# Forward-state decay on GpSimd, state and value copies on ScalarE, and adaLN weights loaded behind the twelfth x tile

## The chip, the cores and the metric

The kernel runs on all eight cores of one Trainium2 chip; each core computes one batch element of eight, on its own, with no traffic between cores. The metric is the device time of the slowest core, in microseconds. Every engine of a core (TensorE, here PE; VectorE, DVE; ScalarE, ACT; GpSimd, POOL; SyncE, SP) executes its own list of instructions strictly in order, and an instruction waits at the head of its list until the semaphores that it needs have been raised. DMA transfers are issued from the lists of SP and POOL.

## The reference, cut to what matters

One layer of a hybrid backbone over 2048 latent tokens and 256 context tokens of width 1024. Every step below is computed by the kernel.

```python
mod = silu(c) @ w_ada + b_ada                 # six vectors: shift, scale, gate for each half
h   = modulate(rmsnorm(x), sh_a, sc_a)        # the same weights for the context tokens
u   = h @ w_in                                # -> qk, v, o, gates of the mLSTM; q, k, v of the attention
q, k = silu(dwconv(qk))                       # centred conv of width 3
# mLSTM, 4 heads x 128, both directions, state C (128 x 128 per head) carried over chunks:
C = a * C + k.T @ (w * v)                     # forget decay a, chunk by chunk
hid = (q k^T * decay) v + q C                 # normalised by max(|den|, exp(-m))
y_m = rmsnorm(hid) * gain * sigmoid(o)
# windowed attention, 8 query heads, 2 kv heads, |i-j| <= 128, all context keys, a sink logit
x = x + g_a * (concat(y_m, y_a) @ w_out)
x = x + g_f * conv_glu(modulate(rmsnorm(x), sh_f, sc_f))     # width 2816
out = rmsnorm(x) * final_norm
```

## The kernel before, in words

**A planner writes the order.** The program is a set of Python generators ("streams"). Each yields a request that names an engine, the tiles it needs, PSUM banks, ring buffers, a condition (`when`) and a margin (`slack`). Class KB keeps an estimated free time for each engine and an estimated ready time for each tile; `run` takes, again and again, the request that can start earliest and lets its generator put its instructions on the engine's list. So the lists are fixed when the program is built; on the chip only semaphores act. `when` holds a request back in the plan and adds no wait on the chip. `dma` (L202 to L222, the issue at L210) models a transfer: a queue is free at `dma_free`, moves 110 KB/us on SP and 210 on POOL until 50 us of planned time and 300 after it, and the tile is ready 2.0 us later.

**First stretch (to about 205 us).** SP loads sixteen x tiles and two context tiles (512 KB each) through a ring of three buffers, in the order x0 to x9, the two context tiles, x10 to x15 (`sp_loads`, `load_x`); ACT squares (L574) and scales (L618) each, POOL computes the power between the two (L578, L579), PE transposes (L645), ACT and DVE write the modulated tokens to hxT. `norm_tile` sets the dictionary `x_of` when a load is planned. POOL loads weights: eight 1 MB pieces of w_ada for the first two vectors (`wada`), wkvg, wqa, eight wq blocks, then `ada_rest`: sixteen quarters of the other four vectors (`adst`, read as 1 MB of f32, written as 512 KB of bf16) through two buffers. `ada_quarter` (L941 to L949) takes a buffer, issues the load, and asks PE for sixteen small matmuls (`fm_mm`, L685) with a margin of 3.0; DVE adds the bias (L689), and after that the buffer is handed on. The buffers lie where q of heads 2 and 3 is written, so the last ten conv pieces wait for all sixteen quarters. `kvg_tile` and `qa_tile` compute the attention's k, v, gates and q (L720), apply the rotation and send q and k through DMA transposes on SP (`ya<-qrb`, `kaT<-krb`). `conv_piece` does q and k of the mLSTM (L901, L906, L910, L922 and L925/L926 or L929).

**Second stretch (about 205 to 400 us).** `proj_v` (L1076 to L1086) makes the mLSTM values of eighteen tiles, one PE group of eight matmuls each and a copy from PSUM to V1 on DVE (L1083); `proj_o` the output gate. `attn_slot` does one block of keys for one tile of queries (PE L1235, ACT exp L1240, for 30 of 78 a mask on DVE L1245), `attn_fin` closes a tile (PE L1264). The forward chain of states, `chain_step` (L1179 to L1193), has nineteen steps in the list CH, two for the backward start and seventeen forward: POOL weights v (L1129), PE multiplies (L1142), `state_add` (L1147) adds the PSUM pair to the f32 state on DVE (L1149) and multiplies it by the decay (L1155), both on DVE here, and DVE copies the state as bf16 to `c0` (L1191, sixteen times) or `Cbf` (L1193, once). `state_add` takes an engine for the decay; the backward chain later already calls it with "pool", and copies its state on ACT (L1417). When the values are done, the first four blocks of w_out are loaded, when the output gates are done the other four; `scale_wout` multiplies each by the gate g_a (L1304), blocks 0, 2, 4, 6 on DVE and 1, 3, 5, 7 on POOL.

**Third stretch (about 370 to 550 us).** The backward pass over the tiles (`back_vw`, `back_kt`, `back_step`, `mlstm_tile`), the output projection (`out_tile`), the second norm. It starts when the forward chain is complete and all output gates are done (`m_ready`).

**Last stretch (to the end).** The channel mixer, with PE busy all the time: up projections (L720) and down projections (L1738).

## Time and profile before

| | us |
|---|---|
| three runs | 1102.88, 1004.25, 1097.25 |
| their median | 1097.25 |
| the profiled execution | 995.61 |
| its span, slowest core | 994.1 |
| spans of the eight cores | 983.7 to 994.1 |

The profile is that of the slowest core. Per engine it gives busy time; the windows give it per stretch of time, together with the clock that TensorE was granted (1.00 is 2.4 GHz, 0.50 is 1.2 GHz) and the mean busy share of the sixteen DMA engines. "Idle before" is the time an engine stood still ahead of an instruction, with what ended that wait. In a group line, `pp` is PSUM, and buffer numbers are left out.

### The profile page before, as it was taken

How to read it: one execution, taken by the hardware profiler on the slowest of the kernel's cores; microseconds unless marked ns; L12 is line 12 of the kernel's file. 1: busy time of each engine (PE TensorE's matmuls, PEld its weight loads, DVE VectorE, ACT ScalarE, POOL GpSimd, SP SyncE). 2: the span in 40 equal slices, each digit the busy share in tenths (PEclk: the TensorE clock that was granted, in tenths of full speed). 3: DMA queues.
4: the chain of work that ended last, by engine and by line, in shares of the span. 5: the costliest groups of instructions: out<-in, count | busy, mean ns of one | idle time of the engine just before them, and what ended most of it. 6: DMA issues, size and time to landing. Idle time of an engine off the chain costs nothing.

```text
span 994.1 us, 18515 instructions; the slowest of 8 cores (983.7 to 994.1 us)
## 1 busy us (share of the span) xinstructions
PE 826.5 (83%) x5658; PEld 450.6 (45%) x5658; DVE 632.3 (64%) x1236; ACT 454.3 (46%) x784; POOL 352.6 (35%) x435
## 2 busy tenths in 40 slices
PE   0163788788689886668989999999999999999995
PEld 0132455444344434344544555555545555555552
DVE  0041477578787778576876665655655656666777
ACT  0265644364456566576876442213422233223453
POOL 2143476555221138676652550003210033001244
PEclk9995899899799998799999999999999999999998
DMA  9989989950000035332322952112320134000124
GB/s 139 209 203 216 144 81 114 98 96 16 7 14 16 13 59 104 79 80 76 85 72 58 158 97 33 25 29 44 64 46 10 22 54 75 2 1 12 64 85 191
DMA packets 65167, 74.29 MB, mean 75 GB/s; under 512 B 32176, under 2 KB 48560, under 8 KB 64688
## 3 DMA queue, kind: packets, MB, share of 16 engines
q0 software_dynamic: 27008, 37.79, 26.0%
q1 hardware_dynamic: 38064, 35.32, 14.0%
q8 instruction: 50, 0.82, 0.3%
q14 instruction: 45, 0.37, 0.2%
HBM read 95.60 MB, written 8.39 MB: 105 GB/s over the span
## 4 chain that ended last, share of the span: by engine, by line
PE 63%; DMA 14%; DVE 7%; issue 6%; ACT 4%; POOL 4%; SPq 0%; DVEq 0%; ACTq 0%; POOLq 0%
PE pp L720 42%; PE pp L1738 15%; DMA xbuf<-x 4%; DMA adst<-w_ada 3%; DMA wada<-w_ada 3%; DMA ymT<-ytm 2%; PE pp L1264 2%; PE pp L1235 1%; PE pp L645 1%; DVE Cst L1149 1%; DMA xbuf<-ctx 1%; POOL vwb L1129 1%; DMA kaT<-krb 1%; ACT xnb L618 1%; PE pp L1142 1%
## 5 line engine op out<-in xcount | busy, mean ns | idle before, releaser
L720 PE MATMUL pp<-hxT,wub 128*128 128x410 bf16 (+3 forms) x1760 | 325.6, 337 | 1.4 <-ACT ytm L1491 1.4
L720 PEld LDWEIGHTS pp<-hxT,wub 128*128 128x128 bf16 x1760 | 171.5, 98 | 144.3 <-issue 2.7
L1679 ACT ACTIVATE fac<-pp,ffcw 128x410 f32<-128x410 f32 (+1 forms) x110 | 76.0, 691 | 156.6 <-PE pp L720 156.6
L1744 DVE TENSOR_TENSOR x<-pp,x 128x512 f32<-128x512 f32 x128 | 87.3, 687 | 69.2 <-PE pp L1738 69.1
L1699 ACT ACTIVATE fac<-fac 128x410 f32<-128x410 f32 (+1 forms) x110 | 59.7, 543 | 117.0 <-DVE fac L1694 116.7
L1738 PE MATMUL pp<-wdb,qT 128*128 128x512 bf16 x384 | 103.7, 379 | 0.1
L1240 ACT ACTIVATE pT<-pp 128x1024 bf16<-128x1024 f32 x78 | 76.9, 1026 | 41.8 <-PE pp L1235 41.8
L1690 DVE SCALAR_TENSOR_TENSOR fac<-pp,ffcw,fac 128x410 f32<-128x410 f32 (+2 forms) x110 | 70.4, 640 | 38.2 <-ACT fac L1679 34.3
L1738 PE MATMUL pp<-wdb,kT 128*128 128x512 bf16 x320 | 89.9, 379 | 0.4 <-PE pp L720 0.4
L210 POOL DMA_DIRECT2D wub<-w_up x22 | 12.4, 566 | 193.0 <-PE pp L720 193.0
L1694 DVE SCALAR_TENSOR_TENSOR fac<-pp,ffcw,fac 128x410 f32<-128x410 f32 (+1 forms) x110 | 70.9, 644 | 11.5
L720 PE MATMUL pp<-hxT,wq 128*128 128x414 bf16 (+2 forms) x320 | 66.4, 359 | 0.8 <-DVE rt L734 0.5
L1638 POOL TENSOR_TENSOR wdb<-wdb,gfbc 128x1024 bf16<-128x1024 bf16 x22 | 46.9, 2153 | 28.9 <-DMA wdb<-w_down 28.8
L578 POOL TENSOR_SCALAR stat<-stat 128x1 f32<-128x1 f32 x50 | 13.8, 276 | 121.7 <-ACT xnb L574 53.2
L1738 PEld LDWEIGHTS pp<-wdb,qT 128*128 128x128 bf16 x384 | 37.4, 98 | 41.9 <-issue 0.8
L667 DVE TENSOR_SCALAR hxT<-pp,scsh 128x256 bf16<-128x256 bf16 (+1 forms) x73 | 27.8, 431 | 43.6 <-ACT hxT L664 43.5
L1701 DVE TENSOR_TENSOR qT<-fac,pp 128x410 bf16<-128x410 f32 (+1 forms) x60 | 34.6, 578 | 21.6 <-PE pp L720 12.9
L901 ACT ACTIVATE acc<-pp,qkcw 128x410 f32<-128x410 f32 (+2 forms) x44 | 29.8, 679 | 39.9 <-PE pp L720 31.3
L645 PE MATMUL pp<-identb,xnb 128*128 128x128 bf16 x144 | 14.6, 274 | 39.3 <-ACT xnb L618 39.3
L1738 PEld LDWEIGHTS pp<-wdb,kT 128*128 128x128 bf16 x320 | 31.1, 98 | 33.7 <-issue 1.2
L574 ACT ACTIVATE xnb<-xbuf 128x1024 bf16<-128x1024 f32 x18 | 18.9, 1053 | 58.0 <-DMA xbuf<-x 53.4
L1129 POOL TENSOR_TENSOR vwb<-v,gd 128x516 bf16<-128x516 bf16 x15 | 16.7, 1111 | 80.7 <-DVE v L1083 70.2
(171 smaller groups left out, 1441.1 us busy)
## 6 DMA issues: line engine op xcount, KB each, us to landing
wub<-w_up POOLq DMA_DIRECT2D x22, 512.0 KB, 6.4
xbuf<-x SPq DMA_DIRECT2D x16, 512.0 KB, 8.6
adst<-w_ada POOLq DMA_DIRECT2D x16, 512.0 KB, 9.5
x<-x SPq DMA_DIRECT2D x16, 512.0 KB, 4.1
out<-x SPq DMA_DIRECT2D x16, 512.0 KB, 2.7
wdb<-w_down POOLq DMA_DIRECT2D x22, 256.0 KB, 7.0
wada<-w_ada POOLq DMA_DIRECT2D x8, 512.0 KB, 18.5
wq<-w_qk POOLq DMA_DIRECT2D x8, 256.0 KB, 11.3
```

The lines of the kernel that those rows point to most:

```text
L667: kb.op("dve", lambda e, c=c, src=src, d_=d_: e.tensor_scalar(d_, src, scsh[:, sc_i, c:c + 1], scsh[:, sh_i, c:c + 1], ALU.mult, ALU.add), ...
L720: ins = e.matmul(ps1(b)[:, c0:c0 + n], lhs(k), rhs(k), start=(k == 0), stop=(k == KC - 1))
L901: kb.op("act", lambda e: e.activation(ac[:, 0:m], ps1(b)[:, o0 - i0:o1 - i0], AF.Identity, bias=qkcw[:, j, 3:4], scale=qkcw[:, j, 1:2]), r ...
L1240: kb.op("act", lambda e: e.activation(bufof[pk][:].rearrange("p a c -> p (a c)"), ps2(b), AF.Exp, scale=0.125), reads=[PS(b), PS(b + 1)], ...
L1638: kb.op("pool", lambda e: e.tensor_tensor(wd[:], wd[:], gfbc[:], ALU.mult), reads=[w] + GF, writes=[w], dur=2.2)
L1679: kb.op("act", lambda e: e.activation(ac[:, 0:m], ps1(ba)[:, o0 - i0:o1 - i0], AF.Identity, bias=ffcw[:, c, 3:4], scale=ffcw[:, c, 1:2]), ...
L1690: kb.op("dve", lambda e: e.scalar_tensor_tensor(ac[:, s:m], ps1(ba)[:, o0 - i0 - 1 + s:o1 - i0 - 1], ffcw[:, c, 0:1], ac[:, s:m], ALU.mult ...
L1694: kb.op("dve", lambda e: e.scalar_tensor_tensor(ac[:, 0:m - s2], ps1(ba)[:, o0 - i0 + 1:o1 - i0 + 1 - s2], ffcw[:, c, 2:3], ac[:, 0:m - s2 ...
L1699: kb.op("act", lambda e: e.activation(ac[:, 0:m], ac[:, 0:m], AF.Gelu_apprx_tanh), reads=[ak], writes=[ak], dur=t_act(m, 0, False))
L1701: kb.op("dve", lambda e: e.tensor_tensor(gt[:, o0:o1], ac[:, 0:m], ps1(bv)[:, 0:m], ALU.mult), reads=[ak, PS(bv)], writes=[GK(gk, g)], dur ...
L1738: ins = e.matmul(ps1(b), bufof[gk[i]][:, T * 128:(T + 1) * 128], bufof[ws[i]][:, half * 512:(half + 1) * 512], start=(i == 0), stop=(c == ...
L1744: kb.op("dve", lambda e: e.tensor_tensor(xs, ps1(b), xs, ALU.add), reads=[PS(b), ("x1_%d" % T, half)], writes=[("x1_%d" % T, half)], dur=t ...
```

## The change

It has seven parts. (1) The planner's DMA model: queues are free from 6 us on, and a transfer counts with 300 KB/us when the other queue is idle, else with 200 on POOL and 100 on SP. (2) The adaLN quarters may be planned only when the load of the twelfth x tile has been planned too. (3) A quarter's margin on PE is 0.5 instead of 3.0, and its buffer is handed on behind the matmuls. (4) Every second `proj_v` copies on ACT. (5) The decay of the forward chain is on POOL, its bf16 copies on ACT. (6) The condition of `attn_slot` gets an alternative. (7) `scale_wout` gives blocks 4 to 7 to DVE and 0 to 3 to POOL.

```diff
-        self.dma_free = {"sp": 0.0, "pool": 0.0, "act": 0.0}
+        self.dma_free = {"sp": 6.0, "pool": 6.0, "act": 6.0}
...
-        rate = 300.0 if s > 50.0 else 210.0 if q == "pool" else 110.0
+        other = self.dma_free["sp" if q == "pool" else "pool"]
+        rate = 300.0 if other <= s else 200.0 if q == "pool" else 100.0
...
-    def fm_mm(q, j0, nj, piece, pkeys):
+    def fm_mm(q, j0, nj, piece, pkeys, after=None):
...
         kb.op("pe", mm, reads=pkeys + ["sc2"], writes=[PS(b)], dur=0.03 * nj * KC)
+        if after is not None:
+            after()
         yield Req("dve", [PS(b)])
...
-        yield Req("pe", [a], banks=1, slack=3.0)
-        yield from fm_mm(q, 2 * qu, 2, lambda k, j: buf[:, k, j * 128:(j + 1) * 128], [a])
-        R_ad.give(a)
+        yield Req("pe", [a], banks=1, slack=0.5)
+        yield from fm_mm(q, 2 * qu, 2, lambda k, j: buf[:, k, j * 128:(j + 1) * 128], [a], lambda: R_ad.give(a))
...
     def ada_rest(i):
-        yield Req("pool", when=lambda: all(j in wq_of for j in JORD))
+        yield Req("pool", when=lambda: all(j in wq_of for j in JORD) and NCT + 11 in x_of)
...
         mm8(b, lhs, lambda k: wv[:, k, :], 512, hk_ + ["wv"])
-        yield Req("dve", [PS(b)])
-        kb.op("dve", lambda e: e.tensor_copy(V1(ti)[:, :, 0:128], ps1(b).rearrange("p (h d) -> p h d", h=4)),
-              reads=[PS(b)], writes=[V1K(ti)], dur=t_dve(512))
+        if ti % 2:
+            yield Req("act", [PS(b)])
+            kb.op("act", lambda e: e.copy(V1(ti)[:, :, 0:128], ps1(b).rearrange("p (h d) -> p h d", h=4)),
+                  reads=[PS(b)], writes=[V1K(ti)], dur=0.6)
+        else:
+            yield Req("dve", [PS(b)])
+            kb.op("dve", lambda e: e.tensor_copy(V1(ti)[:, :, 0:128], ps1(b).rearrange("p (h d) -> p h d", h=4)),
+                  reads=[PS(b)], writes=[V1K(ti)], dur=t_dve(512))
...
-        yield from state_add(ti, d_, b)
+        yield from state_add(ti, d_, b, "pool")
+        nxt = ti - NCT + 1
+        yield Req("act", [("Cst", d_)])
         prog["chain"] = n + 1
-        nxt = ti - NCT + 1
         if d_ == 0 and nxt >= 0:
-            kb.op("dve", lambda e: e.tensor_copy(c0[nxt][:], Cst[:, 0, :, :]), reads=[("Cst", 0)], writes=["c0_%d" % nxt], dur=0.47)
+            kb.op("act", lambda e: e.copy(c0[nxt][:], Cst[:, 0, :, :]), reads=[("Cst", 0)], writes=["c0_%d" % nxt], dur=0.62)
         elif d_ == 1 and ti == 0:
-            kb.op("dve", lambda e: e.tensor_copy(Cbf[:], Cst[:, 1, :, :]), reads=[("Cst", 1)], writes=["Cbf"], dur=0.47)
+            kb.op("act", lambda e: e.copy(Cbf[:], Cst[:, 1, :, :]), reads=[("Cst", 1)], writes=["Cbf"], dur=0.62)
...
-        yield Req("pe", [("kaT", kblk), qk_], banks=2, rings=[R_pT], when=lambda: prog["slot"] == n and xs_done() and T <= PACE * work[0] / WORK + 1)
+        yield Req("pe", [("kaT", kblk), qk_], banks=2, rings=[R_pT], when=lambda: prog["slot"] == n and xs_done() and (T <= PACE * work[0] / WORK + 1 or work[0] > WORK - 0.1))
...
-    st += [(0.0, more_m()), (0.0, load_xb()), (-0.5, scale_wout(range(0, KC, 2), "dve")), (-0.5, scale_wout(range(1, KC, 2), "pool"))]
+    st += [(0.0, more_m()), (0.0, load_xb()), (-0.5, scale_wout(range(4, KC), "dve")), (-0.5, scale_wout(range(4), "pool"))]
```

## Rows read from the trace of the kernel before

**Rows 1.** Windows: us, then busy us (instructions) per engine, granted clock, DMA share, GB/s
```profile
50.00:130.00 80.00, 47.96 (x354) 29.08 (x354) 32.06 (x76) 50.93 (x78) 36.08 (x56) 0.81 1.01 178
130.00:205.00 75.00, 64.02 (x550) 39.72 (x549) 54.01 (x156) 30.82 (x63) 46.28 (x54) 0.95 0.92 97
205.00:300.00 95.00, 74.15 (x608) 39.08 (x607) 76.54 (x131) 51.07 (x77) 39.14 (x53) 0.91 0.16 32
300.00:363.00 63.00, 59.49 (x532) 28.11 (x529) 48.35 (x83) 38.52 (x45) 13.05 (x13) 1.00 0.18 31
550.00:994.00 444.00, 432.19 (x2308) 225.20 (x2305) 281.66 (x446) 146.32 (x241) 92.46 (x93) 0.99 0.26 56
```
**Rows 2.** Waits of PE, 30 to 130 us: total, times, longest
```profile
PE pp L645 <- ACT xnb L618: 39.3, 5, 15.0
```
**Rows 3.** Timeline of SP, then of POOL: start, length, [idle before]
```profile
75.26 3.91 SPq L210 DMA_DIRECT2D xbuf<-ctx  x2
...
89.64 14.11 SPq L210 DMA_DIRECT2D xbuf<-x  x5
...
75.30 1.86 POOL L210 DMA_DIRECT2D adst<-w_ada  x2
```
**Rows 4.** One window of the last stretch, columns as in rows 1
```profile
700.00:800.00 100.00, 99.77 (x530) 51.59 (x529) 59.25 (x96) 26.78 (x44) 10.28 (x10) 1.00 0.20 33
```
**Rows 5.** Timeline of PE, the first kv groups of x tiles
```profile
128.20 2.03 PE L720 MATMUL pp<-wkvg,hxT 128*128 128x272 bf16 x16
```
**Rows 6.** The tile adst: the wait of PE, and transfers to landing
```profile
  DMA adst<-w_ada: 12.5, 6
...
DMA to landing us min/median/max: 6.4/9.5/21.8
```
**Rows 7.** Groups of DVE, 225 to 375 us: busy, mean ns, idle before
```profile
L1155 DVE TENSOR_TENSOR Cst<-Cst,gd 128x516 f32<-128x516 f32 x19 | 14.9, 785 | 2.3 <-DVE Cst L1149 0.5
...
L1083 DVE CAST v<-pp 128x512 bf16<-128x512 f32 x16 | 11.0, 686 | 0.4 <-PE pp L720 0.4
...
L1191 DVE CAST c<-Cst 128x516 bf16<-128x516 f32 x16 | 6.9, 430 | 2.0 <-DVE Cst L1155 0.8
```
**Rows 8.** Prices elsewhere: min/median/max ns, first and last start
```profile
L1155 POOL TENSOR_TENSOR Cst<-Cst,gd x15: 1039/1046/1884, 377.1 to 501.2; 128x516 f32<-128x516 f32 x15
...
L1417 ACT CAST Cbx<-Cst x8: 621/624/637, 378.5 to 502.4; 128x516 bf16<-128x516 f32 x8
...
L1096 ACT ACTIVATE rt<-pp x16: 597/597/673, 284.3 to 371.6; 128x512 f32<-128x512 f32 x16
```
**Rows 9.** Waits of PE, 205 to 255 us, then 255 to 300 us
```profile
PE pp L1142 <- DVE ktm L1125: 3.5, 1, 3.5
PE pp L1235 <- DVE Cst L1149: 1.6, 1, 1.6
PE pp L1142 <- DVE Cst L1149: 0.9, 1, 0.9
...
PE pp L1142 <- POOL vwb L1129: 3.5, 4, 1.3
```
**Rows 10.** The tail of the attention: POOL, DVE and PE in the timeline
```profile
363.17 2.45 POOL L1304 TENSOR_TENSOR wout<-wout,gabc 128x1024 bf16<-128x1024 bf16 x1 [1.83 <-DMA wout<-w_out]
...
363.56 2.62 DVE L1245 TENSOR_TENSOR pT<-pT,mneg 128x1024 bf16<-128x1024 bf16 x1
...
366.54 1.38 PE L1264 MATMUL pp<-va,pT 128*128 128x65 bf16 x40 [3.23 <-DVE pT L1245]
```
**Rows 11.** Waits of PE on POOL, 355 to 400 us
```profile
PE pp L1142 <- POOL vwc L1129: 2.4, 2, 1.4
...
PE pp L1364 <- POOL vwc L1129: 1.2, 1, 1.2
```
**Rows 12.** The lines L1304 and L1245 over the whole span
```profile
L1304 DVE TENSOR_TENSOR wout<-wout,gabc x4: 1211/1216/1646, 358.1 to 383.9; 128x1024 bf16<-128x1024 bf16 x4
...
L1245 DVE TENSOR_TENSOR pT<-pT,mneg x30: 675/693/2618, 158.4 to 385.5; 128x1024 bf16<-128x1024 bf16 x30
```

## The prediction

> **What bounds the kernel now.** I read the windows first, then the waits of PE in each window, then the timelines of the queues, and the groups of the lines that change last. The windows [rows 1] part the span into stretches with different limits. From 550 us to the end PE is busy 432.2 of 444 us, and nothing of the change touches that stretch: it stays as it is. From 300 to 363 us PE is busy 59.5 of 63 us, so 3.5 us is all that could be won there. From 50 to 205 us the DMA engines' busy share is 1.01 and 0.92: this stretch is bound by transfers, and PE stands idle 32 of 80 us and 11 of 75 us. From 205 to 300 us DMA is at 0.16, PE idles 20.9 of 95 us, and DVE, busy 76.5, is the fullest engine. So the change can pay in two places, the transfers up to 205 us and DVE from 205 to 300 us.
>
> The waits of PE say the same more closely. Between 30 and 130 us PE waits 39.3 us, in five waits, for normalised x [rows 2]; ACT, which normalises, waits in turn for the loads. The first of the five (15.0 us, to 56 us) comes before more than two tiles are there, so 24.3 us are of interest. The sixteen adaLN quarters cost PE 12.5 us in six waits [rows 6].
>
> **Base of the sum.** The profiled execution took 995.61 us, 1.5 us more than its span of 994.1. The three runs shown have a median of 1097.25, 10% above it, and a lowest of 1004.25, 0.9% above it. No view of the profile holds those 100 us, so the sum is made on the profiled execution and the forecast is for an execution like it.
>
> **Step 1, the gate behind the twelfth x tile.** Two quarters are issued at 75.30 us; the load of the twelfth x tile is the first of the five issued from 89.64 us on [rows 3]. These two go behind it; the other fourteen are behind it already. What a quarter takes of the DMA engines I take from the window of 700 to 800 us, where weights of the same kind (f32 read, bf16 written, 512 KB) are all that moves: a share of 0.20 of 100 us for 33 GB/s, so 20 us for 3.3 MB, or 3.2 us for 0.52 MB [rows 4]. Two are 6.4 us. Bounds: 0, if x is held by the ring of three buffers and not by the engines; -12, if the next two quarters, which share the engines with the last x loads, move back too. The engines are full there [rows 1], so I take **-6**. Nothing else is moved past: the loads of POOL's queue that come later (wv, wo) wait for q, k and v of the attention, not for the quarters.
>
> **Step 2, the planner's transfer model.** It removes and adds no instruction, it only orders. Until now x was planned as if each queue moved 300 KB/us after 50 us, so transposes of tiles that had not come stood at the head of PE's list. Work that was ready lay behind them: the kv groups of the first eight x tiles run from 128.20 us on, two in 2.03 us [rows 5], so 8 x 1.01 = 8.1 us. Bounds: 0 and -8. A planner that expects x later puts such groups first, but it may also place other things badly; I take the middle, **-4**.
>
> **Step 3, margin 0.5 and early hand-on.** The plan lets a quarter land 0.95 + 1024/300 + 2.0 = 6.4 us after its issue begins. The trace's smallest is 6.4, its median 9.5 [rows 6]. So the median is 3.1 us later than planned; the margin of 3.0 has covered just that, and 0.5 leaves 2.6 us. Queued behind the waiting matmuls on PE is everything: conv pieces, qa and kv groups. Upper bound: all sixteen wait 2.6 us, 41.6, less the 12.5 already paid, +29. Lower bound: with the x loads out of the way the existing waits shrink, at most -10. The waits now are 12.5/6 = 2.1 us each; with two buffers in turn, one wait gives the transfer of the other buffer the same time, so about eight wait: 8 x 2.1 - 12.5 = **+4**. The early hand-on saves the plan one DVE add per quarter, which lies beside other work: 0.
>
> **Step 4, DVE relieved.** From DVE go nineteen decays of 0.785 us, 14.9; seventeen state copies of 0.430, 7.3; nine of the eighteen value copies of 0.686, 6.2 [rows 7]: 28.4 us. To POOL come 19 x 1.046 = 19.9 us, to ACT 17 x 0.624 + 9 x 0.597 = 16.0 us [rows 8]. Both have room: from 205 to 363 us (158 us) POOL is busy 52 and ACT 90 [rows 1]. What is on the path is not the 28 us but PE's waits for DVE: from 205 to 300 us these are 3.5 + 1.6 + 0.9 us directly, and 3.5 us for weighted values, which POOL makes only after the value copy [rows 9]: 9.5 us. After 300 us PE is the bound and nothing is won. New waits: on POOL the next weighting of values is queued behind the decay, which waits for DVE's add; on ACT an exp of the attention is queued behind the state copy, which waits for the decay. A step grows by 1.046 - 0.785 = 0.26 us and a hand-over; nineteen of them make +5 if the chain set the pace. But sixteen state copies lie in 150 us [rows 7], 9 us apart, while add, decay and copy take 0.7 + 1.05 + 0.62 us; the chain waits for values, not for itself. Bounds -10 and +5; I take **-6**, near the larger part of the 9.5 us.
>
> One row speaks against the step. A mask on DVE (L1245) takes 0.69 us at the median and 2.62 us when it meets a scaling on POOL; PE then waited 3.23 us for it [rows 10, 12]. The Trainium skill, "SBUF — State Buffer", section "Who interferes with whom", has the rule: a DVE instruction with two SBUF inputs and a GpSimd instruction that reads SBUF share a read port, and the second to start is blocked until the first is done. By that rule nineteen more decays can each hold up a mask or an output-gate product; the sum would then keep the relief of DVE only in part. The trace agrees in kind. It is a rival below.
>
> **Step 5, w_out.** POOL keeps four scalings (2.3 us) and DVE four of 1.22 us [rows 12], but POOL's now all come with the first four blocks, at the tail of the attention, and DVE's with the last four. At the start of the backward pass POOL loses two; PE waited there 2.4 + 1.2 us for values weighted on POOL [rows 11]: down to -4. At the tail two more scalings on POOL can meet a mask like the one above: up to 2 x 3.2 = +6. I take **0**. Where DVE does two more, 2.4 us, PE is not waiting for w_out but for the first backward tiles.
>
> **Step 6, the alternative in attn_slot.** T is at most 15, and 15 x work/WORK + 1 reaches 15 at 14/15 of the work, before the new condition can hold. It does nothing: 0.
>
> **The sum.** 995.6 - 6 - 4 + 4 - 6 + 0 = **983.6 us**, a gain of 1.2%. Its own range: with steps 1 and 4 doubled, 972; with both halved, step 2 at nothing and half of the +6 of step 5, 997.
>
> **Rivals.**
>
> *The order falls out well.* Steps 1 and 2 work together: x comes early and PE has ready work wherever it doesn't. Steps 1, 2 and 4 near their far ends, step 3 at nothing: -10 - 8 - 10 = -28, **968 us**. For it: 24.3 us of waits for x with ready work behind them, DMA engines that are full. Against it: transfers up to 205 us are the same in number, so the quarters and with them the last ten conv pieces cannot end much earlier.
>
> *The relief is eaten on the shared port.* Each of nineteen decays holds up one two-input DVE instruction for its full 1.05 us: 20 of the 28 us come back, DVE stays the bound from 205 to 300 us, step 4 gives nothing, and step 5 costs 3. 995.6 - 6 - 4 + 4 + 3 = **993 us**. For it: the mask of 2.62 us. Against it: decays come every 9 us, and a mask runs for 0.7.
>
> *The quarters stall PE.* Place: the sixteen groups of matmuls on the tile adst, in PE's order. Price: 2.6 us each, +29 net, instead of +4. With the other steps as forecast: 995.6 - 6 - 4 + 29 - 6 = **1009 us**. It decides from the point where step 3 costs more than the 16 us that the others give, that is (16 + 12.5)/16 = 1.8 us of waiting for each quarter. For it: six of sixteen wait even with the margin. Against it: a late PE gives the transfer behind it time.
>
> *The change doesn't do what it says* holds for step 6 alone.
>
> **How the numbers follow.** Forecast 0.42, good order 0.30, shared port 0.14, stalled quarters 0.14. Low end: steps 1, 2, 4 and 5 at their far ends, -12 - 8 - 10 - 4 = -34, 962; high end: the stalled quarters, 1009. About 2 in 10 lie outside, on both sides. Over 2% is 20 us, about what a measurement of this kernel can tell from no change: below 975.7 lie nine tenths of the good order and 0.15 of the forecast, 0.27 + 0.06 = 0.33; above 1015.5 lie nearly half of the stalled quarters and a little for an order that falls out badly, 0.10; between them 0.57.
>
> **What would show it.** Step 1: no adst issue on POOL ahead of the load of the twelfth x tile on SP, the last square of x (L574) before 110 us. Step 2: kv groups of x tiles on PE before 100 us, and the wait for normalised x from 30 to 130 us near 30 us; the granted clock of 50 to 130 us above 0.81. Step 3: the wait of PE for adst, 12.5 us now: near 17 for the forecast, over 29 for the rival. Step 4: DVE busy from 205 to 300 us well under 76 of 95 us and PE's waits for DVE there near 3 us; for the shared port, L1245 and L1099 with means above 1.1 us. Step 5: no scaling on POOL after the backward pass has begun. The prediction is wrong if the last stretch changes, if the stretch to 205 us doesn't get shorter, or if the time falls although DVE's waits stay.

## The result and the profile after

The changed kernel takes 993.7 us (median of 20 runs), the kernel before 1002.72 us beside it: a ratio of **0.9933, interval 0.9912 to 0.9955**, 7 us less, within 2%. The ratio is that of the faster runs: it leaves out those between 1086 and 1117 us, four of the twenty before and three of the twenty after. The forecast was 983.6 us from a profiled execution of 995.61 us, a gain of 12.0 us. The profiled execution after took 993.7 us (span 991.9, core 2), 1.9 us less than the one before.

The windows of the changed kernel, as in [rows 1], and three more stretches:

```profile
0.00:50.00 50.00, 6.45 (x147) 5.58 (x148) 3.34 (x16) 8.72 (x13) 11.02 (x26) 1.00 0.97 173
50.00:130.00 80.00, 55.28 (x372) 31.78 (x371) 36.67 (x85) 51.82 (x80) 42.12 (x61) 0.83 1.08 180
130.00:205.00 75.00, 66.26 (x551) 40.53 (x549) 53.72 (x145) 32.65 (x65) 43.67 (x51) 0.91 0.88 97
205.00:300.00 95.00, 87.55 (x779) 45.85 (x778) 70.83 (x128) 69.05 (x102) 52.38 (x68) 0.98 0.18 34
300.00:363.00 63.00, 52.96 (x496) 27.35 (x495) 41.90 (x59) 43.93 (x61) 30.23 (x26) 0.92 0.31 49
363.00:400.00 37.00, 20.51 (x196) 13.38 (x195) 23.19 (x59) 19.27 (x43) 22.65 (x26) 0.73 0.40 89
400.00:550.00 150.00, 118.60 (x832) 68.06 (x831) 103.15 (x261) 98.31 (x214) 77.90 (x106) 0.92 0.28 74
550.00:994.00 444.00, 429.80 (x2300) 224.11 (x2297) 278.96 (x440) 144.84 (x238) 92.20 (x93) 0.99 0.24 52
```

The three stretches of the kernel before that [rows 1] leaves out:

```profile
0.00:50.00 50.00, 5.55 (x144) 5.21 (x144) 1.53 (x11) 7.17 (x11) 9.97 (x24) 1.00 0.96 175
363.00:400.00 37.00, 21.52 (x290) 14.78 (x288) 29.07 (x57) 22.91 (x38) 27.11 (x25) 0.85 0.48 84
400.00:550.00 150.00, 121.61 (x882) 69.46 (x883) 109.08 (x279) 106.56 (x237) 88.49 (x120) 0.94 0.29 74
```

Add up PE's busy time. By 205 us the changed kernel has 127.99 us, the one before 117.53: 10.5 us ahead. By 300 us it is 215.54 against 191.68: 24 us. By 550 us only 13 are left, since PE does 6.5 us less from 300 to 363, 1.0 and 3.0 less after that.

Busy time overstates what is done, though: over the whole span it is 837.4 us against 826.5, for 5673 and 5668 matmul records. The granted clock from 300 to 400 us is 0.92 and 0.73, before it was 1.00 and 0.85. Counted in matmul records, the numbers in brackets, the changed kernel is 22 ahead at 205 us, 193 at 300, 63 at 400 and 13 at 550. At the 2300 records in 444 us of the last stretch, 13 are 2.5 us, and the span is 2.2 us shorter. So the front won more than the forecast gave it, and the backward pass gave nearly all of it back. The first and last matmul of the backward states say the same, before and then after:

```profile
L1142 PE MATMUL pp<-vwc,ktmb x60: 217/220/315, 375.3 to 498.8; 128*128 128x129 bf16 x60
```
```profile
L1149 PE MATMUL pp<-vwc,ktmb x60: 217/220/315, 350.6 to 494.0; 128*128 128x129 bf16 x60
```

It starts 24.7 us earlier and ends 4.8 us earlier: 123.5 us have become 143.4.

PE's waits from 30 to 130 us, as in [rows 2], and the view of the tile adst, as in [rows 6]:

```profile
PE pp L723 <- DVE hxT L668: 8.6, 3, 3.6
PE pp L723 <- DMA wqa<-w_qa: 8.2, 1, 8.2
PE pp L646 <- ACT xnb L619: 8.2, 4, 5.0
```
```profile
  DMA adst<-w_ada: 13.8, 4
...
DMA to landing us min/median/max: 6.2/8.4/15.2
```

The wait for normalised x fell from 39.3 to 8.2 us; waits for the modulated tokens and for wqa took part of its place. The quarters cost 13.8 us in the whole span, 12.5 before. How it fell is in PE's timeline, first before, then after:

```profile
39.22 1.87 PE L645 MATMUL pp<-identb,xnb 128*128 128x128 bf16 x16 [1.23 <-ACT xnb L618]
56.05 1.86 PE L645 MATMUL pp<-identb,xnb 128*128 128x128 bf16 x16 [14.96 <-ACT xnb L618]
57.71 5.21 PE L720 MATMUL pp<-wqa,hxT 128*128 128x512 bf16 x16
```
```profile
38.99 1.86 PE L646 MATMUL pp<-identb,xnb 128*128 128x128 bf16 x16 [0.76 <-ACT xnb L619]
49.10 5.46 PE L723 MATMUL pp<-wqa,hxT 128*128 128x512 bf16 x16 [8.25 <-DMA wqa<-w_qa]
55.82 1.05 PE L646 MATMUL pp<-identb,xnb 128*128 128x128 bf16 x16 [1.26 <-ACT xnb L619]
```

Both kernels transpose the next tiles at 56 us. But the changed list has a query group of the first two tiles ahead of that transpose, and it runs in time that PE spent waiting before.

PE's waits from 205 to 300 us, the three longest, as in [rows 9]. PE now idles 7.5 us there, 20.9 before:

```profile
PE pp L1014 <- ACT esink L1008: 1.8, 1, 1.8
PE pp L1149 <- POOL vwb L1136: 1.3, 1, 1.3
PE pp L723 <- DVE acc L913: 1.0, 2, 0.8
```

The lines of the w_out scalings and of the masks over the whole span, as in [rows 12], and DVE's groups of masks and output-gate products from 205 to 363 us (busy, mean ns, idle before), in the changed kernel and then in the one before:

```profile
L1312 POOL TENSOR_TENSOR wout<-wout,gabc x4: 2131/2572/2577, 328.0 to 335.2; 128x1024 bf16<-128x1024 bf16 x4
L1312 DVE TENSOR_TENSOR wout<-wout,gabc x4: 1212/1216/2062, 358.2 to 363.7; 128x1024 bf16<-128x1024 bf16 x4
...
L1253 DVE TENSOR_TENSOR pT<-pT,mneg x30: 679/822/2624, 142.1 to 368.4; 128x1024 bf16<-128x1024 bf16 x30
```
```profile
L1253 DVE TENSOR_TENSOR pT<-pT,mneg 128x1024 bf16<-128x1024 bf16 x28 | 28.9, 1045 | 5.3 <-ACT pT L1248 5.2
L1106 DVE SCALAR_TENSOR_TENSOR og<-rt,gainh 128x512 bf16<-128x512 f32 x16 | 15.1, 945 | 9.5 <-ACT rt L1103 9.4
```
```profile
L1245 DVE TENSOR_TENSOR pT<-pT,mneg 128x1024 bf16<-128x1024 bf16 x23 | 21.5, 947 | 5.5 <-ACT pT L1240 5.5
L1099 DVE SCALAR_TENSOR_TENSOR og<-rt,gainh 128x512 bf16<-128x512 f32 x13 | 10.9, 838 | 7.0 <-ACT rt L1096 6.9
```

The three longest waits of PE from 300 to 400 us are behind the masks, which now stand among DVE's four scalings, and behind the first tiles of the pass:

```profile
PE pp L1272 <- DVE pT L1253: 7.2, 3, 4.3
PE pp L723 <- DMA ymT<-ytm: 5.6, 1, 5.6
PE pp L1149 <- DVE fsm L1364: 2.8, 1, 2.8
```

### The profile page after: what moved, and what is told of

It reads as the page before. It is cut to its first block, busy times and chain, and to the rows that moved or that the text cites. A ratio compares the mean times of both kernels' runs of the same rounds, so it can differ in the third digit from the quotient of the medians.

```text
span 991.9 us, 18582 instructions; the slowest of 8 cores (978.7 to 991.9 us)
## 1 busy us (share of the span) xinstructions
PE 837.4 (84%) x5658; PEld 456.6 (46%) x5658; DVE 611.8 (62%) x1191; ACT 468.6 (47%) x810; POOL 372.2 (38%) x454
## 4 chain that ended last, share of the span: by engine, by line
PE 67%; DMA 14%; issue 5%; DVE 5%; ACT 5%; POOL 3%; SPq 0%; DVEq 0%; POOLq 0%; ACTq 0%
PE pp L723 44%; PE pp L1746 15%; DMA adst<-w_ada 4%; DMA xbuf<-x 4%; DMA wada<-w_ada 3%; PE pp L1272 2%; DMA ymT<-ytm 2%; PE pp L1243 2%; DMA wv<-w_v 1%; PE pp L646 1%; PE pp L1149 1%; ACT pT L1248 1%; PE pp L1124 1%; DVE pT L1253 1%; ACT xn L1547 1%
## 5 line engine op out<-in xcount | busy, mean ns | idle before, releaser
L1646 POOL TENSOR_TENSOR wdb<-wdb,gfbc 128x1024 bf16<-128x1024 bf16 x22 | 46.8, 2143 | 20.9 <-DMA wdb<-w_down 20.9
L1162 POOL TENSOR_TENSOR Cst<-Cst,gd 128x516 f32<-128x516 f32 x34 | 38.9, 1143 | 41.3 <-DVE Cst L1156 36.3
L579 POOL TENSOR_SCALAR stat<-stat 128x1 f32<-128x1 f32 x50 | 13.8, 276 | 100.7 <-ACT xnb L575 42.1
L723 PE MATMUL pp<-wout,ymT 128*128 128x512 bf16 x128 | 38.0, 425 | 11.0 <-DMA ymT<-ytm 6.2
L723 PEld LDWEIGHTS pp<-hxT,wq 128*128 128x128 bf16 x320 | 32.1, 103 | 32.3 <-issue 12.4
L1136 POOL TENSOR_TENSOR vwc<-v,gd 128x516 bf16<-128x516 bf16 x32 | 34.1, 1068 | 32.5 <-PE pp L1373 19.2
L723 PE MATMUL pp<-wqa,hxT 128*128 128x512 bf16 x128 | 36.3, 439 | 11.9 <-DMA wqa<-w_qa 8.2
```

The source lines that it names most:

```text
L723: ins = e.matmul(ps1(b)[:, c0:c0 + n], lhs(k), rhs(k), start=(k == 0), stop=(k == KC - 1))
L1136: kb.op("pool", lambda e: e.tensor_tensor(bufof[vk][:], V1(ti)[:], gd[:, 1, ti, d_, :].unsqueeze(2).to_broadcast([128, 4, 129]), ALU.mult) ...
L1162: kb.op(eng, lambda e: e.tensor_tensor(cs, cs, gd[:, 2, ti, d_, :].unsqueeze(2).to_broadcast([128, 4, 129]), ALU.mult), reads=[("Cst", d_) ...
L1646: kb.op("pool", lambda e: e.tensor_tensor(wd[:], wd[:], gfbc[:], ALU.mult), reads=[w] + GF, writes=[w], dur=2.2)
```

## The experiments

All experiments, the two bases included, are built with one edit: each DMA transpose on SP's queue is done as plain DMAs of its 128 x 128 blocks, which leaves the blocks untransposed. The lists of the other engines and the plan stay as they were. Apart from the two bases no version was run with the transposes in it.

```diff
-            return e.dma_start_transpose(out=out, in_=in_)
+            return [... e.dma_start(out=out[:, g, :], in_=in_[:, g * 128:(g + 1) * 128]) for g in range(nb)][-1]
```

The ratio is to the kernel before on the same chip, with its 95% interval. The three times are medians over the cores of the profiled execution with a mean granted clock of 0.935 or more: first and last matmul of the backward states ("first", "last"), start of the last matmul of the down projections ("end"). One unit in the third decimal of a ratio is 1.0 us; a number in brackets behind a difference is its half-width, the half of its 95% interval.

```
                 steps in it     ratio   interval          first   last    end
(before)         none            1                          371.0  494.5  977.8
(after)          1 2 3 4 5       0.9933  0.9912-0.9955      346.3  490.5  976.6
s_before         none            1.0076  1.0039-1.0113      373.5  499.7  983.7
s_after          1 2 3 4 5       0.9953  0.9919-0.9987      347.3  487.5  975.5
s_model          2               0.9955  0.9917-0.9993      349.4  489.5  977.1
s_quarters       1 3             1.0206  1.0146-1.0266      379.6  508.5 1001.6
s_relief         4               1.0119  1.0022-1.0216      366.4  493.5  985.1
s_wout           5               1.0127  1.0064-1.0189      374.1  500.9  987.0
s_model_quarters 1 2 3           1.0109  1.0054-1.0164      364.8  497.2  989.7
s_no_relief      1 2 3 5         1.0102  1.0041-1.0164      360.2  502.2  989.9
s_no_wout        1 2 3 4         0.9871  0.9826-0.9916      341.0  474.5  967.0
s_no_gate        2 3 4           0.9924  0.9888-0.9959      344.1  478.2  971.3
s_no_margin      1 2 4           0.9847  0.9792-0.9902      352.3  479.5  963.2
s_model_relief   2 4             0.9830  0.9775-0.9885      335.6  466.9  960.8
s_line_before    none, line      1.0146  1.0069-1.0222      383.8  502.5  993.3
s_line_after     1 to 5, line    0.9951  0.9908-0.9994      362.7  481.8  973.9
s_line_no_wout   1 to 4, line    0.9898  0.9833-0.9964      361.4  480.0  971.8
s_hold_after     1 to 5, hold    0.9922  0.9889-0.9954      366.8  483.9  975.8
s_wub_later      1 to 5, loads   0.9925  0.9893-0.9956      346.9  482.0  973.8
s_mr_wub         2 4, loads      0.9861  0.9780-0.9942      336.4  472.5  962.8
```

**The bases.** The edit is the one shown above.

> The stand-in for the kernel before: each of the 66 DMA transposes is replaced by plain DMAs of its 128 x 128 blocks on the same queue, so the 66 blocks that should be transposed are moved as they are; every list of instructions but SP's is that of the kernel before. Expected: the same stages, a start of the backward pass (first L1142 on ktmb) within 10 us of 375 us, ratio to the kernel before 0.97 to 1.01. Only differences between stand-ins are read from here on.

> The same stand-in for the changed kernel. Theory 'absorbed' (the front part wins about 24 us, the backward pass gives most of it back through order and waits, whatever the transposes cost): backward pass starts 15 to 25 us earlier than in the stand-in of before, last transposed norm tile less than 10 us earlier, end 3 to 8 us earlier (0.992 to 0.997 of the stand-in). Theory 'collision' (the loss hangs on transposes that land late next to w_up loads): plain moves land sooner, so the stand-in keeps more, 10 us or more at the end (under 0.990).

The plain copies cost 0.8%; the step from one base to the other is 0.9953 - 1.0076 = -0.0123 (half-width 0.0050), nearly twice the originals' -0.0067 (0.0022). The sign is that of the originals, single microseconds are not; that the other steps would act alike in the originals is taken from this one pair and not shown. Most of the lead goes in both forms: of 26 us at the start of the pass 8 are there at the end, in the originals 1 of 25. The theories are not parted here. By the ratio, 12 us, it is 'collision', by the ends 8.2 us apart it is the edge of 'absorbed'. Part of the 12 us comes with single cores: 12 of 72 core records of s_before show a mean granted clock under 0.935, none of 80 in s_after (more on them at the end of the next section).

**Step 2 alone**, the planner's transfer model.

```diff
-        rate = 300.0 if s > 50.0 else 210.0 if q == "pool" else 110.0
+        other = self.dma_free["sp" if q == "pool" else "pool"]
+        rate = 300.0 if other <= s else 200.0 if q == "pool" else 100.0
```

> Step 2 of the forecast alone (the planner's times for transfers; in a stand-in of the kernel before). Reading of the two traces: the changed kernel is 10.5 us of PE work ahead by 205 us, and the first query projection starts 7.7 us earlier. Theory 'the model reorders the loads': first query projection near 50 us as in the changed kernel (57.5 in s_before), fifth adaLN quarter group and convolution 4 us or more earlier, first backward step 5 to 10 us earlier than in s_before. Rival 'the quarters do it': within 3 us of s_before everywhere up to the first backward step. End by both: 0 to 6 us earlier than s_before, 1.001 to 1.008 of the kernel before.

By the ratio it gains 12 us, as much as the whole change. Part of that comes with the low cores of s_before, since s_model has none; the ends, taken without such cores, lie 6.6 us apart. The first backward step comes 24 us earlier; the first query projection came at 49.1 us, 57.5 in s_before. PE's waits from 30 to 130 us, s_before and then s_model:

```profile
PE pp L645 <- ACT xnb L618: 36.6, 4, 18.0
```
```profile
PE pp L646 <- ACT xnb L619: 11.2, 3, 9.1
PE pp L721 <- DMA wqa<-w_qa: 8.7, 1, 8.7
PE pp L686 <- DMA xbuf<-ctx: 7.3, 1, 7.3
```

So the 39.3 us of [rows 2] hung on the planner, and 25 us of the 36.6 go with an edit that changes only the order. Waits of 8.7 and 7.3 us, for wqa and for a context tile, come in their place.

**Steps 1 and 3 alone**, the quarters (the early hand-on is in it, not shown).

```diff
-        yield Req("pool", when=lambda: all(j in wq_of for j in JORD))
+        yield Req("pool", when=lambda: all(j in wq_of for j in JORD) and NCT + 11 in x_of)
...
-        yield Req("pe", [a], banks=1, slack=3.0)
+        yield Req("pe", [a], banks=1, slack=0.5)
```

> Steps 1 and 3 alone (later adaLN quarters behind the twelfth tile of x, earlier hand-on of their buffers; stand-in of the kernel before). Theory 'the quarters do it': convolution's last projection 6 us or more earlier than in s_before, first backward step 5 to 12 us earlier. Rival 'the model does it': within 3 us of s_before up to the first backward step, or later. End by the plan's order 1.000 to 1.012 of the kernel before.

Slower by 13 us, and later than s_before at the start of the pass (379.6 against 373.5): 'the model does it' holds. PE's wait for the quarters hardly changes, 7.9 us against 7.2, but its wait for normalised x is 46.0 us against 36.6.

**Step 4 alone, and the change without it** (the value copies on ACT are in it, not shown).

```diff
-        yield from state_add(ti, d_, b)
+        yield from state_add(ti, d_, b, "pool")
...
-            kb.op("dve", lambda e: e.tensor_copy(c0[nxt][:], Cst[:, 0, :, :]), ...
+            kb.op("act", lambda e: e.copy(c0[nxt][:], Cst[:, 0, :, :]), ...
```

> The stand-in of before with parts 4 and 5 alone (decay on POOL, state copies and half of the value copies on ACT). Forecast, step 4: -6 us. Theory 'absorbed': the backward pass starts 10 to 15 us earlier than in the stand-in of before, the end gains less than half of that. Theory 'specific loss' (the gain is lost only where w_out split and early w_up loads of the whole change are): the end gains all of it. Rival 'shared port': masks on DVE (L1245) with a mean over 1.1 us, the start of the backward pass unmoved.

> The changed kernel (stand-in) without step 4: decay of the forward states, bf16 states and all value copies on DVE, as before. Theory 'DVE bounds 205 to 300 us once the weights are early': DVE busy above 76 us of these 95 and PE under 80, last value projection 10 us or more later than the 318.5 of s_after, first backward step 10 to 16 us later than its 347; of that a third to all arrives at the end, 0.998 to 1.010 of the kernel before. Rival 'the relief hides': first backward step within 4 us of s_after and end within 3 (0.992 to 0.998).

Alone it brings nothing at the end (+4 us, half-width 10), although the last value projection came 21 us earlier (329.0 against 349.9 us) and the last attention tile 17. The pass starts 7 us earlier, less than 'absorbed' said; 'specific loss' falls, since the end gains nothing although the w_out split is not in it, and so does 'shared port', since the mean mask from 205 to 363 us takes 0.80 to 0.93 us on the eight cores, 0.94 to 1.02 in s_before. Taken out of the changed kernel, its absence costs 15 us, as 'DVE bounds' expected. The stretch from 205 to 300 us, s_no_relief and then s_after, columns as above:

```profile
205.00:300.00 95.00, 77.38 (x666) 39.41 (x666) 77.02 (x134) 51.09 (x71) 32.25 (x46) 0.95 0.18 32
```
```profile
205.00:300.00 95.00, 88.60 (x779) 46.50 (x778) 70.66 (x128) 69.12 (x102) 52.50 (x68) 0.96 0.19 34
```

Without the relief PE does 77.4 us there and DVE is its equal; with it PE does 88.6.

**Step 5 alone, and the change without it.**

```diff
-    ... scale_wout(range(0, KC, 2), "dve") ... scale_wout(range(1, KC, 2), "pool")
+    ... scale_wout(range(4, KC), "dve") ... scale_wout(range(4), "pool")
```

> The stand-in of before with part 7 alone (w_out blocks 0 to 3 scaled on POOL, 4 to 7 on DVE). Forecast, step 5: 0 (-4 to +6 us). Theory 'specific loss': 6 us or more slower than the stand-in of before. Theory 'absorbed': no more than 2 us either way.

> The changed kernel (stand-in) with the split of the w_out scalings as before (even pieces on DVE, odd ones on POOL). Theory 'collision' (DVE's four scalings in a row delay the masks and the first output tile, which starts 38 us behind the first backward step in the changed kernel and 32 in the one before): first output projection 4 us or more earlier, end 4 to 8 us earlier than s_after, ratio to the kernel before 0.988 to 0.991. Rival 'order' or 'absorbed': end within 3 us of s_after (0.9953).

Without the split the changed kernel is 8.2 us faster (half-width 5.7), first output projection on the tile ya at 378.2 instead of 383.4 us: as 'collision' said. But its adaLN had ended 4 us earlier in that execution already (188.4 against 192.3), where the split has nothing to act on, so of the 8.5 us at the end about half are the split's. Alone it costs 5 us (7), which parts no theory, and s_no_relief against s_model_quarters shows -0.7 (8).

**One order behind a line.** The planner holds the backward pass until attention and w_out are planned, and sets all its clocks equal there. Behind the line both kernels then have the same order on PE, DVE, ACT and POOL.

```diff
-        return prog["chain"] == len(CH) and ("o", NT - 1) in pdone and ("o", NT - 2) in pdone
+        ok = ... and prog["fin"] == NT and all(k in kb.made for k in WOK)
+        if ok and "line" not in prog:
+            prog["line"] = max(list(kb.efree.values()) + list(kb.dma_free.values()))
+            kb.efree.update({e: prog["line"] for e in kb.efree})
+            kb.dma_free.update({e: prog["line"] for e in kb.dma_free})
+        return ok
```

> The kernel before (stand-in) with a line drawn in the planner only: the backward pass, its value weights and its transposes are planned behind the last attention tile and the scaled w_out, with all planned clocks set equal there, so that the order written out behind the line is, on PE, DVE, ACT and POOL, the same one as in s_line_after. Nothing waits on the chip that did not wait before. By the plan it costs some us of overlap against s_before (1.0076 of the kernel before): 1.00 to 1.02 by both theories. It is the base for s_line_after.

> The changed kernel (stand-in) with the same line. Theory 'order' (the lead of some 25 us is lost in the backward pass because the planner, fed with other due times, writes another order for it): with one order behind the line the lead stays, the last instruction comes 15 to 25 us before that of s_line_before, a ratio to it of 0.975 to 0.985, and the pass takes the same time within 4 us in both. Theory 'absorbed' (the pass ends by something that does not move with its start: transfers, the granted clock, work that has to be done anyhow): the pass is longer by 12 us or more than in s_line_before and the last instruction comes at most 8 us earlier, ratio above 0.992.

> s_line_after with the w_out scalings split as before; behind the line the order is the same as in s_line_after and s_line_before. Theory 'collision' (the split itself costs, by DVE's and POOL's scalings ahead of the masks and the first output tile): last attention tile 4 to 6 us earlier than the 359.0 of s_line_after and all of it at the end, ratio 0.988 to 0.991 of the kernel before. Rival 'order' (the split only cost because another order was written behind it): within 2 us of s_line_after, 0.993 to 0.997.

The changed front starts the pass 21.1 us earlier, ends it 20.7 earlier and ends 19.4 earlier; the ratio of the two is 0.9951 / 1.0146 = 0.981. The states on core 4, s_line_before and then s_line_after:

```profile
L1142 PE MATMUL pp<-vwc,ktmb x60: 217/220/315, 383.8 to 503.1; 128*128 128x129 bf16 x60
```
```profile
L1149 PE MATMUL pp<-vwc,ktmb x60: 217/220/315, 366.7 to 485.0; 128*128 128x129 bf16 x60
```

119 and 118 us: with one order, a pass that starts 17 us earlier on this core takes no longer. So it is the order written for the pass that lost the lead, not something on the chip that an earlier pass runs into, and 'absorbed' falls. The line is no gain by itself: s_line_after starts the pass 15 us later than s_after and ends with it (973.9 against 975.5 us). To the kernel before it costs 10 us (993.4 against 983.7). So what the line forbids, a pass planned into the end of the attention, was worth 10 us in the old order and nothing in the new; that is where most of the lead went. The split costs 5.3 us here (7.9), as 'collision' said, but 2.1 at the end of the profiled execution, as 'order' said; the run doesn't part them.

**The pass held until attention is planned.**

```diff
-        return prog["chain"] == len(CH) and ("o", NT - 1) in pdone and ("o", NT - 2) in pdone
+        return ... and prog["fin"] == NT
```

> The changed kernel (stand-in) where the planner starts the backward pass only once the last attention tile is planned; in the changed kernel attention still has 20 us to go when it starts, in the one before 14. Theory 'single buffers' (steps begun before attention ends run with one score buffer and one ymT buffer, since the others are given by attention's end, and the order so written is a slow one): the pass is shorter by 12 us or more than the 143 of s_after and the end is no later, 0.985 to 0.996 of the kernel before. Theory 'absorbed': what the later start costs comes on top, end 5 to 15 us later than s_after, 1.000 to 1.010.

The pass takes 117 us instead of 140 and ends the kernel within 0.3 us of s_after. So the 20 us by which the changed kernel starts it earlier, beside the end of the attention, are worth nothing, as 'single buffers' expected; that it is the buffers and not another part of the order wasn't tried by itself.

**The first up-projection loads behind the first output tile**, in the changed kernel and in the best version.

```diff
-    when=lambda: prog["fin"] == NT
+    when=lambda: prog["fin"] == NT and ("om", NT - 1) in kb.made
```

> The changed kernel (stand-in) with the first loads of the up-projection's weights planned behind the first output tile. In the changed kernel PE waits for the transposed first tile ymT at its first output projection (5.6 us there, 7.9 in s_after), and three such loads stand issued just ahead of it. Theory 'the early loads are in the way' (the shared transfers hold up the first output tile and so the pass): that wait 3 us or less, first output projection 4 us or more earlier than the 383.4 of s_after, end 4 us or more earlier, 0.986 to 0.992 of the kernel before. Rival 'latency of the pass itself': wait above 5 us as before, end within 3 us of s_after, 0.993 to 0.998.

> s_model_relief (steps 2 and 4 alone, 0.983) with the same later loads. Theory 'the early loads are in the way': 3 us or more earlier, 0.975 to 0.981 of the kernel before, and the waits for ymT before 420 us, 10.9 us in s_model_relief, under half. Rival: within 0.003 of s_model_relief, 0.980 to 0.986.

A miss. PE's wait for the first tile ymT, 7.9 us in s_after and 10.9 in s_model_relief, stays, s_wub_later and then s_mr_wub, 340 to 420 us:

```profile
PE pp L723 <- DMA ymT<-ytm: 8.2, 1, 8.2
```
```profile
PE pp L721 <- DMA ymT<-ytm: 9.7, 2, 8.9
```

The ends move by -1.7 and +2.0 us. So the loads are not what PE waits for there; that it is the pass's own latency is the rival's reading, and no run shows it by itself. In s_wub_later the first output projection on ya came 3.7 us earlier and the pass ended 5.5 us earlier, of which 1.7 arrive. ymT is filled by plain copies here; of the transposes, which PE waited 5.6 us for, the runs say nothing.

**Steps in company.** Steps 2 and 4, then steps 1, 2, 3, then the two halves of the quarters.

> Steps 2 and 4 together (planner's transfer times, relief of DVE), quarters and w_out as before; stand-in. Step 2 alone took s_before's 1.0076 to 0.9955; step 4 alone took it to 1.0119, but its absence from the changed kernel cost 1.5%. Theory 'relief pays once PE is ahead' (with the loads in the better order DVE bounds 205 to 300 us): first backward step 8 us or more earlier than the 349.4 of s_model, 0.978 to 0.988 of the kernel before, at or below s_no_wout (0.9871), which has the quarters on top. Rival 'relief only repairs what the quarters cost': within 0.004 of s_model, 0.992 to 1.000.

> Steps 1, 2 and 3 together; stand-in of the kernel before. With s_model (0.9955), s_no_relief (these three and the w_out split: 1.0102) and s_no_wout (these three and the relief: 0.9871) it tells what quarters, split and relief do in company. Theory 'the split costs 0.5 to 0.8% everywhere': 1.002 to 1.006. Rival 'relief is worth 1.5% only beside the split': 0.992 to 0.998.

> s_no_wout without the condition on the twelfth tile of x (part of step 1; step 3 stays). Theory 'the quarters cost' (alone they gave 1.0206): 0.980 to 0.985, earlier by 2 us or more than s_no_wout at every point from the convolution on. Rival 'the quarters pay in this company': later than s_no_wout at 205 us and at the end, 0.989 to 0.996.

> s_no_wout with step 3 undone (margin 3.0 and the buffer handed on behind the sum again); the condition on the twelfth tile stays. Theory 'step 3 pays': the group's matmuls stand later in PE's order, later quarters are requested later, adaLN's last matmul 5 us or more later than the 188.4 of s_no_wout, end 3 us or more later, 0.990 to 0.998. Rival 'step 3 costs' (PE is held at quarters that have not landed): 0.981 to 0.985 and PE's waits for quarters under half.

Steps 2 and 4 alone give 0.9830, the lowest ratio of all, and their interval ends below where those of the changed kernel (0.9912) and of s_after (0.9919) begin: in this form, a version that beats both. The interval doesn't part it from s_no_margin and s_mr_wub. On top of step 2, the relief is worth 0.9955 - 0.9830 = 12.5 us (6.7) and the quarters cost 15.4 (6.7). That ratio of s_model_quarters, 1.0109, fits neither of its two theories (1.002 to 1.006, 0.992 to 0.998). With step 4 there too, the margin costs 9.4 us (6.6) without the condition, and no more than its interval with it (2.4); the condition alone costs 1.7 (7.8). Beside the margin of 0.5 the condition seems to gain, 0.9924 - 0.9871 = 5.3 us (5.7), as 'the quarters pay in this company' said. PE's matmuls on the quarters and its waits for them, s_no_gate and then s_no_margin:

```profile
L686 PE MATMUL pp<-sc,adst x256: 163/163/168, 88.1 to 189.9; 128*128 128x2 bf16 x128
...
  DMA adst<-w_ada: 11.8, 5
```
```profile
L686 PE MATMUL pp<-sc,adst x256: 163/163/208, 106.7 to 237.0; 128*128 128x2 bf16 x128
```

With the old margin PE never waits for a quarter, and the last one is 47 us later; at the end that costs nothing (963.2 against 971.3 us, and against 967.0 in s_no_wout, which differs in step 3 alone). 'Step 3 pays' is not borne out.

## Why the forecast was wrong

The sign was right and 993.7 us lies in the range, but that is luck: errors of opposite sign met. The sum is wrong in four of its terms and in adding them. That the rival of the shared port gave 993 us is luck too, as its mechanism did not show (below).

- **The step that failed first: the terms were carried whole to the end.** The third stretch got no term but step 5's 0. The front started the backward pass 24.7 us earlier, and the pass, planned anew, took 20 us longer. With one order behind the line 19.4 of 21.1 us arrive; the old order gains 10 us by not having the line, the new one nothing. A planner that is handed other due times writes another list for everything behind them; the forecast treated that list as fixed.
- **Step 2 was mis-sized:** -4 with bounds 0 and -8; alone it is -12 (half-width 5) by the ratio and -6.6 by the ends without low cores, so it was too small, and by the ratio out of its bounds. The step put the first wait of 15.0 us aside, since it "comes before more than two tiles are there". Two tiles are enough: a query group of theirs runs in it. The kv groups of the x tiles, from which the -4 came, moved only from 128.20 to 120.16 us.
- **Steps 1 and 3 had the wrong sign:** -6 + 4 = -2; alone they cost 13 us (7), on top of step 2 15 (7). The condition did what it says (first quarters issued at 90.38 us, behind the load of the twelfth x tile). PE's wait for quarters is 13.8 us, under the 17 expected, and the rival's +29 was not seen. The price is not in that wait; in s_quarters it is the wait for x that grew, 36.6 to 46.0 us, which step 1 was to shorten. With step 4 beside it most of the price goes with the margin. Why the order around the quarters comes out worse stays open.
- **Step 4: the mechanism was right, the size wrong.** DVE fell from 76.5 to 70.8 us of 95 and PE's waits there to small change, as expected. It is worth 12 to 24 us with step 2 beside it, against 6 forecast; nothing by itself. The forecast counted PE's waits for DVE, 9.5 of the 20.9 us that PE idled there. It left out 5.4 us of waits for the attention's exps and 4.2 for the sink, both on ACT; in the changed kernel they are 0.5 and 1.8 us. Part of that is not the relief's: in s_no_relief, without it, they are 2.2 and 1.8 us.
- **Step 5:** 0 forecast, in four companies 5.1, -0.7, 8.2 and 5.3 us: a cost of some 4 us, inside its bounds. There is no scaling on POOL after the pass has begun, as expected; instead the last masks stand among DVE's four, and PE waited 7.2 us for masks from 300 to 400 us, before only the 3.23 us of [rows 10].
- **Step 6** is nothing: with and without it the lists of all engines are the same.
- **The shared port** doesn't decide. From 205 to 363 us the mean mask took 1045 ns, 947 before, the mean gate product 945, 838 before: 28 x 0.10 + 16 x 0.11 = 4.5 us of DVE, not 20. In s_model_relief, the version with the lowest ratio, the mean mask took 1038 ns and the product 1017 (medians over the cores), 987 and 747 in s_model: longer, and still 12.5 us faster. The Trainium skill, "SBUF — State Buffer", "Who interferes with whom", is borne out in kind (masks of up to 2624 ns), not at a price that eats the relief.
- **The last stretch** changed little, as said (429.8 and 432.2 us of 444); the last x square was at 118.0 us, not ahead of 110, and in the kernel before at 115.3: the loads did not get faster.

Part of the gain is of another kind, in the originals too. In the runs of the kernel before that were taken beside s_before and s_after, 22 of 120 core records show a mean granted clock under 0.935, with a median span of 997 us against 989.8 for the rest; of the changed kernel, in its own runs, none of 136 does, and the median is 986.6 us. The slowest core at 0.935 or more has a median span of 994.2 before and 991.9 after. So of the 7 us, some 2 to 3 are the order's, and the rest seems to come with those cores. Why they appear is open: s_model and s_after show none (of 64 and 80), but s_no_margin and s_model_quarters, which have step 2 as well, show 2 and 4 of 32.

## What to carry to other kernels

When a planner writes the order, a change of its times is a change of the whole program: run each edit alone and in company, and hold the order behind the place of the edit fixed before a gain at the front is counted at the end. A wait of PE names what it waits for, not what could have run in its place; ask which ready work the list keeps behind it. An engine that relieves another pays only once the bound in front of it is gone: here the same edit was worth nothing alone, and 12 to 24 us in company.

## What was not expected of the hardware

Cores of one program and one execution differ in the granted clock from 205 to 363 us, though not from 550 us on, where PE is fullest: there core 6 below has 1.00. Windows of s_before, core 1 and then core 6:

```profile
205.00:300.00 95.00, 79.38 (x640) 40.62 (x638) 78.61 (x137) 49.42 (x67) 33.36 (x32) 0.90 0.15 31
300.00:363.00 63.00, 56.11 (x506) 26.51 (x506) 48.90 (x81) 38.59 (x45) 15.35 (x14) 0.97 0.16 31
```
```profile
205.00:300.00 95.00, 79.09 (x580) 40.63 (x588) 71.53 (x125) 49.41 (x74) 35.58 (x51) 0.77 0.18 31
300.00:363.00 63.00, 62.00 (x463) 28.18 (x470) 44.60 (x79) 34.51 (x40) 10.55 (x12) 0.81 0.07 14
```

Core 6 did 1043 matmul records where core 1 did 1146, though PE was busy 62 of 63 us; the spans are 1005.2 and 989.7 us. The 0.81 is not a mean of 1.00 and 0.50. Read in windows of 10 us, core 6 has 0.81 in each from 280 to 370 us, core 1 has 1.00 in each from 280 to 350; the matmuls on wv and hxT have a median of 437 ns on core 6 and 379 on core 1. So it is a level of its own, and it lasts. One such window of each, core 1 and then core 6:

```profile
310.00:320.00 10.00, 8.90 (x89) 4.38 (x88) 9.13 (x17) 4.48 (x6) 1.24 (x1) 1.00 0.07 15
```
```profile
310.00:320.00 10.00, 9.80 (x48) 3.71 (x48) 7.42 (x15) 6.88 (x8) 1.05 (x1) 0.81 0.06 13
```

Such cores come in pairs of neighbours, 0 and 1, 2 and 3, 4 and 5, 6 and 7. In the 172 executions behind the ratios of this document, 54 pairs have a core under 0.935; in 50 of them the other is under it as well, in three it is at 0.935.

And what the loads of the first 200 us give to a core it keeps: in s_line_after adaLN's last matmul comes at 185.5 us on core 5 and 195.3 on core 0, the pass starts at 357.2 and 369.3, the end is at 968.3 and 977.3. Within one program a lead arrives; it was lost only between programs with another order behind it.
